# New set-up order, converted weight loads and a transposed pool branch in a hybrid attention block

### What is the reference?

```
mod = c @ w_ada + b_ada
shift, scale, gate = jnp.split(mod, 3, axis=-1)
h = rms_norm(x, norm_g) * (1.0 + scale[:, None, :]) + shift[:, None, :]
proj = h @ w_in                       # 1024 -> q, k, v, u (512 each) and z (1024)
q = rms_norm(q by head); k = rms_norm(k by head)
a_out = chunk_attention(q, k, v, rel_bias)         # own chunk of 64 and 8 left ones
p_out = multiscale_pool(u, w_pool, pool_scale)     # trailing means over 2, 4, 8, 16 tokens,
                                                   # minus the token, then a linear per group
y = jnp.concatenate([a_out, p_out], axis=-1) * jax.nn.silu(z)
x = x + gate[:, None, :] * (y @ w_out)
```

### What does the change do?

- k, v, q and z columns of `w_in` are loaded by POOL's queue straight into the bf16 matrix `Wb`, converted by the DMA (`load_weights`: two loads of 128x4x512 each for k, v and q, two of 128x4x1024 for z). All casts by ACT and DVE go, and SP's list no longer has these loads. PE's `weights` waits for the loads.
- DVE adds six of eight row blocks of scale and shift; the last two are summed on PE by fp32 matmuls with a matrix `cb` that holds c in every column. The shift of tile 0 is added from PSUM.
- The fold of u is cut into eight calls, two at a time between projections of tile 4, and the step s = 4 is written out by hand on all engines. u of tile 3 comes after it.
- z of tile 4 is projected in step 5 in the midst of tile 5's projections, into the output's banks; steps 5 and 6 have an order of their own.
- Outputs: tiles 4 and 5 in step 7, then one per step. The folds of `w_out` move to steps 6 and 7; the gate's and w_out's blocks land in ten buffers, four of them inside `Wob`.
- Pool transposed: z's second half is computed with channels on partitions (`proj_zT`, 32 matmuls of 128 columns), the conv likewise, its part from the tile before with 16 columns only, and DVE's `y_pool` writes straight into `yT`. Only the attention half of y is transposed (PE or DMA) and copied.

```diff
         def emitted(s):
-            if s - 2 < NHALO + 4:
-                return {8: (4, 5), 9: (6, 7)}.get(s, ())
+            if s < NHALO + 4:
+                return (NHALO, NHALO + 1) if s == NHALO + 3 else ()
             return (s - 2,) if s - 2 < NT else ()
...
-            for n in range(16, 24):
-                k, half = (n - 16) % 4, (n - 16) // 4
-                staged(n, w_in[k * 256:(k + 1) * 256, 512 + half * 512:1024 + half * 512].rearrange("(a p) c -> p a c", p=128))
             load_x(2)
             load_x(3)
...
+            load_x(4)
+            load_x(5)
+            sp.wait_ge(S["v_in0"], 16)
+            for g in range(4):
+                staged(16 + g, w_uT[g * 128:(g + 1) * 128, :])
+            sp.wait_ge(S["modsum"], 4)
+            sp.dma_start(out=wst, in_=wpl_d).then_inc(S["wpl_in"], 16)
...
+            for m in range(4):
+                load_gate(m)
+            sp.dma_start(out=biasT[:].rearrange("p a b -> p (a b)"), in_=biasT_d).then_inc(S["bias_in"], 16)
             load_x(6)
...
+            sp.wait_ge(S["z_in0"], 16)
+            for m in range(4, 8):
+                load_gate(m)
...
+            def proj_zT(j, b):
+                take(b)
+                for c in range(4):
+                    for kc in range(8):
+                        w0 = 2560 + c * 128
+                        m = pe.matmul(bank[b][:, c * 128:(c + 1) * 128], lhsT=Wb[:, kc, w0:w0 + 128], rhs=hT[j % 3][:, kc, :], start=(kc == 0), stop=(kc == 7))
+                m.then_inc(S["z1_mm"], 1)
...
-                    pe.matmul(bank[b][:, gs], lhsT=Acur[:, gs], rhs=ub[j % 3][:, gs], start=True, stop=False)
-                    m = pe.matmul(bank[b][:, gs], lhsT=Aprv[:, gs], rhs=ub[(j - 1) % 3][:, gs], start=False, stop=True)
+                    g16 = slice(g * 128, g * 128 + 16)
+                    pe.matmul(bank[b][:, gs], lhsT=ub[j % 3][:, gs], rhs=Acur[:, gs], start=True, stop=False)
+                    m = pe.matmul(bank[b][:, g16], lhsT=ub[(j - 1) % 3][:, gs], rhs=Aprv[:, g16], start=False, stop=True)
...
+            for part in range(2):
+                pe.wait_ge(S["acc_added"], 7 * part + 7)
...
+                for i in range(2):
+                    pe.matmul(bank[2 * part + i][:, :], lhsT=ones[:], rhs=acc[:, part * D + i * 512:part * D + (i + 1) * 512], start=True, stop=False)
+                for kc in (6, 7):
+                    pe.wait_ge(S["stage_in%d" % kc], 16 * (part + 1))
+                    for i in range(2):
+                        m = pe.matmul(bank[2 * part + i][:, :], lhsT=cb[:, kc - 6, :], rhs=stage[kc][:, i * 512:(i + 1) * 512], start=False, stop=(kc == 7))
...
-            stats(0)
-            stats(1)
-            cast_kv(0)
-            copy_hT(0)
-            stats(2)
-            cast_kv(1)
+            stats(0)
+            stats(1)
+            copy_hT(0)
+            stats(2)
...
+            copy_hT(NHALO + 1)
+            copy_kT(NHALO)
+            stats(NHALO + 2)
+            copy_u(NHALO - 1)
+            copy_u(NHALO)
...
-                dve.tensor_tensor(out=yb[j % 2][:, 512:1024], in0=bank[at("conv", j)][:, :], in1=sz[j % 2][:, 512:1024], op=ALU.mult).then_inc(S["ypool_set"], 1)
+                dve.tensor_tensor(out=yT[j % NYT][:, 512:1024], in0=bank[at("conv", j)][:, :], in1=sz[j % 2][:, 512:1024], op=ALU.mult).then_inc(S["ypool_set"], 1)
...
+            def load_weights(sems, c0, c1):
+                for i, sem in enumerate(sems):
+                    pool.dma_start(out=Wb[:, 4 * i:4 * i + 4, c0:c1], in_=w_in[512 * i:512 * (i + 1), c0:c1].rearrange("(a p) c -> p a c", p=128)).then_inc(S[sem], 16)
+
+            x_rstd(0)
+            x_rstd(1)
+            pool.wait_ge(S["stage_in4"], 16 * 2)
+            load_weights(("k_in0", "k_in1"), 512, 1024)
+            load_weights(("v_in0", "v_in1"), 1024, 1536)
+            x_rstd(2)
+            for s in range(NHALO):
+                k_rstd(s)
+                if s < 3:
+                    x_rstd(s + 3)
+                if s == 0:
+                    load_weights(("q_in0", "q_in1"), 0, 512)
+                if s == 2:
+                    load_weights(("z_in0", "z_in1"), 2048, 3072)
```

More of the change, by code:

```diff
@@ L333, in _ @@
+            for dst, src in ((Ac0, Ac0_d), (Ap0, Ap0_d), (Ac, Ac_d), (Ap, Ap_d)):
+                sp.dma_start(out=dst[:], in_=src).then_inc(S["band_in"], 16)
+            for m in range(8, 12):
+                late_staged(m, w_out[(m - 8) * 128:(m - 7) * 128, :])
             load_x(8)
+            for m in range(12, 16):
+                late_staged(m, w_out[(m - 8) * 128:(m - 7) * 128, :])
             load_x(9)
-            for m in range(8, 16):
-                late_staged(m, w_out[(m - 8) * 128:(m - 7) * 128, :])
+            load_xr(NHALO)
@@ new lines, in _ @@
+            proj(a, 0, BQ, "q_mm", "qn_set", no(a))
+            proj(a, 1, BK, "k_mm", "kn_set", a + 1)
+            scores(b, 1)
+            proj(a, 2, at("v", a), "v_mm", "v_set", no(a))
+            pv(b, 0)
+            proj(a, 3, at("u", a), "u_mm", "u_set", nu(a))
+            scores(b, 2)
+            pv(b, 1)
+            proj(b, 4, at("out0", b), "z0_mm", "z0_set", no(b))
+            turn_q(a)
+            scores(b, 3)
+            proj_zT(b, at("out1", b))
+            conv(b)
+            turn_k(a)
@@ new lines, in _ @@
+            scores(b, 4)
+            pv(b, 2)
+            proj(a, 4, at("z0", a), "z0_mm", "z0_set", no(a))
+            turn_h(a + 1, h_bank(a + 1))
+            pv(b, 3)
+            proj_zT(a, at("z1", a))
+            conv(a)
+            pv(b, 4)
+            b, a = NHALO + 1, NHALO + 2
+            scores(b, 0)
+            pe.wait_ge(S["hT_set"], a + 1)
+            proj(a, 0, BQ, "q_mm", "qn_set", no(a))
+            pe.wait_ge(S["gate_added"], 9)
+            summed(0, gate_row[:, 0:512], "gatesum", "gate_set", 1)
@@ L600, in _ @@
+            turn_k(a)
+            scores(b, 4)
+            turn_h(a + 1, h_bank(a + 1))
+            proj_zT(a, at("z1", a))
+            pv(b, 3)
+            conv(a)
+            pv(b, 4)
+            for s in range(NHALO + 3, LAST + 1):
                 a, b, c, nxt = stages(s)
                 outs = emitted(s)
-                if b is not None:
-                    scores(b, 0)
-                if a is not None:
-                    if by_dma(a):
-                        pe.wait_ge(S["hT_in%d" % (a % 2)], turned(a))
-                    else:
-                        pe.wait_ge(S["hT_set"], a + 1)
-                    proj(a, 0, BQ, "q_mm", "qn_set", no(a))
-                    proj(a, 1, BK, "k_mm", "kn_set", a + 1)
@@ L638, in _ @@
-                if outs:
-                    outp(outs[0], 1)
-                if a is not None and not by_dma(a):
+                scores(b, 0)
+                if by_dma(a):
+                    pe.wait_ge(S["hT_in%d" % (a % 2)], turned(a))
+                else:
+                    pe.wait_ge(S["hT_set"], a + 1)
+                proj(a, 0, BQ, "q_mm", "qn_set", no(a))
+                proj(a, 1, BK, "k_mm", "kn_set", a + 1)
+                scores(b, 1)
+                pv(b, 0)
+                if not by_dma(c):
+                    turn_y(c)
```

469 lines of the change are left out of this document (220 added, 249 removed), and 3 rows, old and new, of the table SEMAPHORES.

### What does the profiler show before the change?

How to read it: one execution, slowest core, us unless ns; L and a number is a source line. 1 busy time by engine, 2 the same in 40 slices (tenths; PEclk the granted TensorE clock), 3 DMA queues, 4 the chain that set the end, 5 groups by cost and what they waited for, 6 DMA issues and landing times.

```text
span 722.2 us, 15931 instructions; the slowest of 8 cores (712.9 to 722.2 us)
## 1 busy us (share of the span) xinstructions
PE 626.2 (87%) x5100; PEld 317.6 (44%) x5184; DVE 499.6 (69%) x653; ACT 386.2 (53%) x666; POOL 225.7 (31%) x247
## 2 busy tenths in 40 slices
PE   0246777777898999999999999999999999999986
...
GB/s 235 276 319 300 211 204 268 141 64 106 154 132 118 88 108 137 139 142 135 128 144 137 133 146 136 126 142 139 140 126 151 134 132 133 103 103 104 104 88 110
DMA packets 112135, 107.14 MB, mean 148 GB/s; under 512 B 89395, under 2 KB 89907, under 8 KB 111926
## 3 DMA queue, kind: packets, MB, share of 16 engines
...
## 4 chain that ended last, share of the span: by engine, by line
PE 77%; DMA 7%; DVE 4%; issue 4%; ACT 3%; SPq 3%; POOL 2%; DVEq 0%; ACTq 0%; POOLq 0%
PE bank L424 44%; PE bank L538 15%; PE Sc L492 7%; PE O L515 7%; DMA sb_shared<-w_ada 2%; DMA sb_xt<-xo 2%; DMA sb_xt<-xh 2%; SPq L245 2%; POOL sb_rq L1138 1%; DVE sb_hb L853 1%; PE O L575 1%; PE bank L459 1%; PE bank L460 1%; ACT sb_shared L753 1%; PE bank L557 1%
## 5 line engine op out<-in xcount | busy, mean ns | idle before, releaser
L424 PE MATMUL bank<-sb_Wb,sb_hT 128*128 128x512 bf16 x1552 | 370.8, 388 | 21.8 <-ACT sb_Wb L774 4.8
L424 PEld LDWEIGHTS bank<-sb_Wb,sb_hT 128*128 128x128 bf16 x1608 | 149.7, 99 | 188.9 <-issue 34.3
L756 ACT ACTIVATE sb_shared<-sb_shared 128x1024 bf16<-128x1024 f32 x96 | 101.4, 1057 | 123.1 <-DVE sb_shared L929 122.7
L929 DVE TENSOR_TENSOR sb_shared<-Sc,sb_biasT 128x1024 f32<-128x1024 f32 x95 | 116.2, 1223 | 33.9 <-PE Sc L492 30.3
L538 PE MATMUL bank<-sb_Wob,sb_late 128*128 128x512 bf16 x468 | 115.1, 385 | 2.9 <-issue 0.7
L753 ACT ACTIVATE sb_shared<-Sc,sb_bcol 128x256 bf16<-128x256 f32 x252 | 98.5, 477 | 13.2 <-PE Sc L492 13.2
L1138 POOL TENSOR_TENSOR sb_rq<-sb_ssq,sb_mhalf 128x8 f32<-128x8 f32 x32 | 79.1, 2471 | 60.8 <-DVE sb_ssq L864 55.0
L907 DVE SCALAR_TENSOR_TENSOR sb_shared<-sb_shared,bank 128x512 f32<-128x512 f32 x64 | 43.8, 687 | 76.3 <-ACT sb_shared L733 76.2
L1154 POOL DMA_DIRECT2D out<-sb_xr x31 | 19.3, 623 | 189.0 <-DVE sb_xr L952 189.0
L515 PE MATMUL O<-sb_Vaug,sb_shared 128*128 128x65 bf16 x1280 | 68.1, 196 | 6.2 <-ACT sb_shared L756 3.6
L492 PE MATMUL Sc<-sb_qT,sb_kT 64*128 64x128 bf16 x1264 | 63.7, 221 | 9.5 <-DVE sb_shared L929 5.0
...
## 6 DMA issues: line engine op xcount, KB each, us to landing
...
```

The lines of the kernel that those rows point to most:

```text
L424: m = pe.matmul(bank[b][:, :], lhsT=hT[j % 3][:, kc, :], rhs=Wb[:, kc, n * 512:(n + 1) * 512], start=(kc == 0), stop=(kc == 7))
L756: act.activation(out=pT[n % NPT], in_=sbb[(biased(j, u) - 1) % 2], func=AF.Exp).then_inc(S["p_set"], 1)
L929: dve.tensor_tensor(out=sbb[(n - 1) % 2], in0=S_[:].rearrange("p a b -> p (a b)"), in1=biasT[:, u - 2, :], op=ALU.add).then_inc(S["s_biase ...
```

### How fast was the old version?

| | us |
|---|---|
| median of three runs | 721.39 (720.35 to 721.82) |
| the profiled execution | 723.68 |
| its span (slowest core, core 4) | 722.2 |
| spans of the eight cores | 712.9 to 722.2 |
| PE, DVE, ACT, POOL busy | 626.2, 499.6, 386.2, 225.7 |

### What happened to the run time?

The edit saved 2.7% of the run time.

| | before | after |
|---|---|---|
| median, beside each other on one chip | 720.87 (4 runs) | 702.53 (4 runs) |
| ratio | | 0.9729, 95% interval 0.9711 to 0.9747 |
| the profiled execution | 723.68 | 702.51 |
| its span | 722.2 (core 4) | 701.0 (core 3) |
| spans of the eight cores | 712.9 to 722.2 | 693.1 to 701.0 |

What follows compares the result with a forecast made beforehand. PE bounds the steady part, DMA the first 80 us, then waits until 238. Terms 13.8 + 7.6 + 1.2 + 6.4 + 1 = 30.0 us take the profiled 723.7 to 693.7, median 691; range 677 to 713.

Steps and rivals of the forecast that it cites:

- the sums: Modulation sums in the set-up, two of eight row blocks moved to PE: counted at nothing, 3 us either way.
- the pool: Transposed z and conv in the steady steps: minus 1 us over 26 tiles, within plus or minus 2.
- Rest of step 5: From tile 4's second scores to the end of step 5: 19.5 us against 27.1 before, minus 7.6.
- rival 1: Weight loads bind the transposed z in the steady steps: plus 44 us, 735, or plus 26, 717; chance 6%.
- Fold and tile 4: Set-up until the second scores of tile 4: these start at 103.3 us against 117.1 before, minus 13.8.
- Step 6: z amid the scores, gate sums on PE, early w_out folds: 22 us against 23.2 before, minus 1.2.
- Steps 7 to 9: First steps that write outputs: 64.3 us against 70.7 before, minus 6.4.
- My own sign of being wrong: Start as forecast, but steps 5 to 9 not adding up to about 106 us after 103.
- (2): Converting loads on GpSimd's queue are slow, or issuing them holds GpSimd: 705 to 719, middle 711; chance 20%.
- (3): Waits shrink further: x6 early (7 us), steps 5 to 7 lose half their waits (7 us): 677; chance 14%.
- (4): Latency of steps 5 to 9 stays as before, only DMA and casts save: 13.8 + 7.6, 700; chance 4% unclear.
- my own case: The whole kernel as forecast by the sum of terms: 680 to 702 us, chance 56%.

Runs made afterwards that it cites:

- the in-place fold: Changed kernel with w_out loaded by GpSimd's converting queue into the matmul operand and multiplied there by the gate in bf16 on DVE alone: ratio 0.9600, 693.40 us.

### Why was the prediction right and wrong?

**Right:** the frame (PE full from step 10 on, nearly everything to win ahead of it); steps 8 and 9; the sums at nothing; the pool. *Rest of step 5* is right in size (19.65 for 19.5), with some luck: the 4.7 us of waits were picked between 0 and 7.7, and the list has 2.7 of waits (0.54 for L956 and 2.12 for the bias add L976, the one that was named) and behind them a stretch at half clock (granted 0.58 from 117.60 to 121.68) that no term had. The 7.5 that it gained is that of the slowest cores; by the medians it is about 5.

The pool came out by the mechanism that was given. Its z takes 1.79 us for 32 matmuls with new weights each, 56 ns apiece, against rival 1 (rows of the changed kernel, steady; answers to the earlier trace rows):

```profile
447.56 1.95 PE L427 MATMUL bank<-sb_hT,sb_Wb 128*128 128x128 bf16 x32
449.35 0.22 PE L464 MATMUL bank<-sb_Ac,sb_ub 128*128 128x128 bf16 x1
449.40 0.17 PE L465 MATMUL bank<-sb_Ap,sb_ub 128*128 128x16 bf16 x1
449.43 0.22 PE L464 MATMUL bank<-sb_Ac,sb_ub 128*128 128x128 bf16 x1
```

The Trainium skill (TensorE: Matmul & The Clock Gate, Back-to-back issue gap) gives about 81 ns for a sustained stream of this kind; the measurement decides for 56. The 16-column matmul takes 449.43 - 449.40 = 0.03 us, below the 0.035 that I had as its lower bound, and from step 10 on 2.1 us were gained where I took 1 for the pool.

**Right by two errors:** *Fold and tile 4*, 104.57 for 103.3. I had halo steps of 4.5 us; they took 70.45 - 64.70 = 5.75 and 75.50 - 70.45 = 5.05, and the fold began at 80.84, not 74.5, since I had counted what PE does and not DVE's `wps`, which stands behind two waits. In its place I had x of tile 6 landing at 99.3 as the bound, 7.3 us past PE's own 96. It bound nothing: ACT took that x (L749) right behind its copy of kT, with no wait, and in the run with the early fold it was there at 93.0. ACT of the changed kernel:

```profile
97.20 1.06 ACT L749 ACTIVATE sb_hb<-sb_xt 128x1024 bf16<-128x1024 f32 x1
```

So the first error (+6.3) stood where the second (-7.3) had been put. The rest, +2.2, is PE's way from the fold to the second scores: 23.7 us (80.84 to 104.57) for the 21.5 of the sum, with the fold's first pair at half clock (3.38 us to the next start; granted 0.52) and a wait of 1.04. The run with `wps` early shows the first error (second scores at 98.2), and its ACT row the second.

**Wrong:** the terms *Step 6* (+3.4) and *Steps 7 to 9* (+5.1, all in step 7). I counted 5 us of waits in step 6 and 4.5 in step 7, and gave no row for either. I had seen that step 7's output needs the last folds and that x rows are loaded after them, and that a fold on POOL lengthens DVE's (3.37 us in the earlier trace rows); I priced them as one wait. They are a chain: gate sums, folds on two engines that held each other up, the output, x rows, the residual that frees the bank, and PE at half clock behind the last stop. The run without folds puts the price of the chain at 9.4 us; the in-place fold gets 7.8 of it back. DVE's add of 1.22 us ended 1.1 us after POOL's fold had (rows at 157.33 and 157.52). The Trainium skill (SBUF — State Buffer, Terms) says that GpSimd and VectorE share a port pair that one of them holds for its whole instruction while the other is blocked; these rows agree. My own sign of being wrong, steps 5 to 9 at about 106 us after the second scores, came out so: they took 219.01 - 104.57 = 114.4.

**Rivals:** (2) fell in the main. The converting loads of 35 to 75 us took 51.1% of the engines for 2.93 MB written, 5.86 read; SP's queue 56.4% for 7.25 MB: per byte read 12% more time, not twice. (3) fell. (4), with 700, came closest in time, and 702.5 lies just above the top of my own case; its reason held in part: steps 6 and 7 gained nothing and became longer, but 5, 8 and 9 gained (its sum has step 5's gain in it, its words don't).

The last 2.3 us of the miss are the step from the profile to the median: I carried the distance of before's profiled run over, and after's profiled run lay at its median.
